# Two modulation words of a dense stage placed behind the first router's logits

## The edit

The tenth word A10 goes from between Qt3 and SigN to between L0 and T1, where the eleventh word A11 stood; A11 goes behind L1. The load order follows: A10's unit is now loaded behind the two units of the output projection. The number of units that Bh1 gives back goes from two to one; A10 gives back its own slot. A10's result now goes to PSUM bank 5 as A11's did, beside it.

```diff
-                "Bh0 Qt3 A10 SigN Qv3 Bh1 Bn L0 A11 T1 L1"
+                "Bh0 Qt3 SigN Qv3 Bh1 Bn L0 A10 T1 L1 A11"
```

## The program it belongs to

```python
c_act = jax.nn.silu(c)
mod = c_act @ w_ada[l] + b_ada[l]          # 1024 -> 6 * 1024
sh1, sc1, g1, sh2, sc2, g2 = jnp.split(mod, 6, axis=-1)
...
# first block, around the change
mixed = (gate_nsa * (o_nsa @ w_br_nsa) + gate_hg * (o_hg @ w_br_hg))
x = x + mixed @ w_out
x = x + hier_moe(rmsnorm(x, ffn_norm), w_grp, b_grp, w_rtr, b_rtr, w_gate, w_up, w_down)
```

## Where the time went without the edit

| what | value |
|---|---|
| median of three runs | 1891.49 us (1890.41 to 1892.83) |
| span of the profiled execution (its own time is not listed apart from the runs above) | 1888.2 us |
| TensorE busy | 1603.2 us, 85% |
| VectorE, ScalarE busy | 451.1 us, 254.9 us |
| moved by DMA | 683.76 MB, 362 GB/s on the mean |

### Profiler output for the unedited kernel

How to read it: one execution, slowest core, us unless ns; L and a number is a source line. 1 busy time by engine, 2 the same in 40 slices (tenths; PEclk the granted TensorE clock), 3 DMA queues, 4 the chain that set the end, 5 groups by cost and what they waited for, 6 DMA issues and landing times. The chain is left out here.

```text
span 1888.2 us, 23754 instructions
## 1 busy us (share of the span) xinstructions
PE 1603.2 (85%) x9872; PEld 778.1 (41%) x9872; DVE 451.1 (24%) x751; ACT 254.9 (13%) x466; POOL 115.8 (6%) x267
## 2 busy tenths in 40 slices
PE   7999998676656768698899999889998899988897
PEld 6665545333323334474533333333333333333333
DVE  2632313110101101596422122121221212211122
ACT  3224222000000001214310000000000000000001
POOL 0030000793000000000000000000000000000000
PEclk9999998887788888898799999999999999999999
DMA  9656866999999999723588999999999999999995
GB/s 328 220 197 253 271 248 206 426 427 428 428 428 428 428 428 426 247 89 146 235 345 365 428 428 428 428 428 428 428 428 428 427 428 428 428 428 428 428 428 219
DMA packets 90559, 683.76 MB, mean 362 GB/s; under 512 B 18135, under 2 KB 21384, under 8 KB 53640
## 3 DMA queue, kind: packets, MB, share of 16 engines
q1 hardware_dynamic: 86466, 678.20, 87.3%
q10 hardware_dynamic: 4038, 4.79, 0.8%
HBM read 681.91 MB, written 1.05 MB: 362 GB/s over the span
## 5 line engine op out<-in xcount | busy, mean ns | idle before, releaser
L1430 PE MATMUL ps<-ring,hT 128*64 128x512 f32 x2048 | 466.3, 612 | 57.7 <-DMA ring<-in_w_dram 57.6
L1430 PEld LDWEIGHTS ps<-ring,hT 128*64 128x64 f32 x2048 | 159.4, 140 | 361.8 <-issue 360.1
L1425 PE MATMUL ps<-ring,hT 128*32 128x256 f32 x2048 | 161.6, 481 | 96.1 <-DMA ring<-in_w_up_dram 61.9
L1473 PE MATMUL ps<-ring,Wp 128*64 128x512 f32 x992 | 216.3, 594 | 14.3 <-ACT Wp L1514 14.3
L1425 PEld LDWEIGHTS ps<-ring,hT 128*32 128x32 f32 x2048 | 81.5, 133 | 177.1 <-issue 123.5
L1473 PEld LDWEIGHTS ps<-ring,Wp 128*64 128x64 f32 x992 | 69.9, 137 | 150.9 <-issue 133.0
L1564 DVE TENSOR_SCALAR Wp<-ps 128x1024 f32<-128x1024 f32 x16 | 19.6, 1225 | 462.9 <-PE ps L1430 462.9
L1507 ACT ACTIVATE mod<-Wp 128x1024 f32<-128x1024 f32 x16 | 17.0, 1061 | 794.9 <-DVE Wp L1564 794.9
L1002 PE MATMUL ps<-ring,hT 128*128 128x512 f32 (+1 forms) x288 | 120.8, 573 | 0.0
L1469 PE MATMUL ps<-ring,m_hidT 128*32 128x512 f32 x480 | 68.3, 720 | 31.0 <-DMA ring<-in_w_down_dram 31.0
L1002 PEld LDWEIGHTS ps<-ring,hT 128*128 128x128 f32 x288 | 53.4, 190 | 57.4 <-issue 55.8
(11 more groups left out here) (459 smaller groups left out, 1427.7 us busy)
## 6 DMA issues: line engine op xcount, KB each, us to landing
ring<-in_w_dram SPq DMA_DIRECT2D x190, 2048.0 KB, 17.1
ring<-in_w_gate_dram SPq DMA_DIRECT2D x32, 2048.0 KB, 19.2
ring<-in_w_up_dram SPq DMA_DIRECT2D x32, 2048.0 KB, 19.9
ring<-in_w_down_dram SPq DMA_DIRECT2D x30, 2048.0 KB, 21.2
ring<-in_w_in_dram SPq DMA_DIRECT2D x14, 2048.0 KB, 16.4
ring<-in_w_ada_dram SPq DMA_DIRECT2D x12, 2048.0 KB, 11.1
ring<-in_w_out_dram SPq DMA_DIRECT2D x4, 2048.0 KB, 16.6
Wp<-in_w_down_dram SPq DMA_DIRECT2D x2, 2048.0 KB, 11.0
```

What stands on the lines that cost most here:

```text
L1425: ins = nt.matmul(ps[r:r + 32, u // 2, c:c + 256], xgT[:, t, x:x + 32], w[:, 512 * t:512 * t + 512].rearrange("q (p b s) -> q b p s", b=2, ...
L1430: ins = nt.matmul(ps[64 * e:64 * e + 64, b, :], xgT[:, 2 * u + t, 64 * e:64 * e + 64], w[:, c:c + 512], start=False, stop=u == 3 and t == ...
L1473: ins = nt.matmul(ps[r, C0 + h, :], hidT[:, 4 * u + t, r], w[:, c:c + 512], start=u == 0 and t == 0, stop=4 * u + t == FT - 1, tile_positi ...
```

## Forecast, written ahead of the run

The prediction took the mixture to be bound by weight loads, with DMA full at 427 GB/s. One more unit, 4.9 us less about 0.5 for holes, gave 1891.5 + 4.4 = 1895.9 us, range 1891.8 to 1898.6.

## Timing with the edit

Change in run time: +0.28%.

| | before | after |
|---|---|---|
| median of ten runs each | 1890.13 us (1888.77 to 1892.83) | 1895.16 us (1892.64 to 1897.3) |
| ratio after to before | | 1.0028, 95% interval 1.0019 to 1.0036 |
| span of the profiled execution | 1888.2 us | 1894.7 us |
| the profiled execution itself | not listed apart | 1896.45 us |
| moved by DMA | 683.76 MB | 683.76 MB |

The changed kernel is slower by 5.0 us on the medians, 0.27%. The ratios in this document stand as recorded, each with its interval; they are not quotients of the two medians and differ from these by up to 0.0005. The profiled execution of after lies 1.3 us above its own median; the spans of the two profiled executions differ by 6.5 us, more than the medians.

A forecast was written before the change was run, and what follows sets the result against it.

The forecast's parts named there:

- The word's removal frees nothing: First dense stage's tail: removing the tenth word's 1.95 us leaves a hole; the next product waits for ScalarE's 1.94 us eviction.
- The eleventh word runs in idle time: Hand-over to the first mixture: the moved eleventh word runs in TensorE's idle time behind the second tile's logits.
- One unit more is 4.9 us, less 0.5 for holes: DMA ring at 297 us: four expert units left, not three; one 2 MB unit costs 4.9 us, transfer holes save about 0.5.
- The mixture's stream hands the delay on: First mixture: weight loads fill DMA at 427 GB/s from 400 to 500 us; its next weights queue behind the extra unit.
- the eleventh word keeps the clock up and the mixture starts 3 us earlier: Hand-over: TensorE's clock stays up, the extra unit vanishes in transfer holes behind 312 us; 1888.5 us, no separate chance given.

The follow-up runs named there:

- the hole filled: Changed kernel plus 64 unread TensorE instructions of the tenth word's shape between last transposes and last attention product: 1895.42 us against 1889.81 for before, ratio 1.0025.

## Afterwards

### Why the prediction was right

The forecast was 1895.9 us, 4.4 us more than the 1891.49 us of the three runs then known; measured were 1895.16 us, 5.0 us more than the 1890.13 us of before in the ten runs beside it. That the two absolute times agree within 0.8 us is partly luck: the three runs of before lay 1.4 us above the ten, and the difference was forecast 0.6 us too small.

**Main cause.** All weights pass through a ring of six slots, and a load waits until a slot is given back. The moved tenth word (A10) gives its slot back some 55 us later (a load goes out on it at 303.56 us; before, at 247.87), so one 2 MB expert unit that the DMA engines used to fetch at 265 us, while they had nothing else, is now fetched behind 299 us, where the DMA engines are already busy and one unit more delays the mixture. Shown from both sides: the order of before with only that slot held longer took 1894.43 us against 1889.81 (ratio 1.0025, 1.0016 to 1.0034), and the changed order with the eleventh word made to need no ring unit, so that no expert unit is delayed, took 1891.17 us against 1890.97 (ratio 1.0001, 0.9992 to 1.0010).

**"The word's removal frees nothing": right.** The attention product behind the old place waits for ScalarE's eviction of the transposed probabilities. With the word gone, TensorE stood idle for 2.03 us and the product began no earlier. A kernel in which seven eighths of the word's products were left out, in the old place, took 0.9992 of the time of before (0.9983 to 1.0001).

**"The eleventh word runs in idle time": right for TensorE, and by luck for the whole.** It was read from TensorE's idle time alone, and left out the slot that the word holds. With the eleventh word (A11) alone moved, the kernel took 1892.17 us against 1889.81 (ratio 1.0016, 1.0006 to 1.0025): the last unit's credit then came when the DMA had run dry, and 308 to 312 us moved 0.46 MB. That this gap is the whole cost was not tried by itself. In the changed kernel a fourth unit covers the gap (442 and 426 GB/s in these four us), so the late credit is hidden by the loss that the tenth word causes.

**"One unit more is 4.9 us, less 0.5 for holes": right in size, and the way it acts is in the queue.** Small loads of the next stage are issued behind the expert units on the same queue. The load that holds the sync engine took 8.12 us in place of 3.52; in the order of before with one slot held longer 8.39, with two 13.28. In the changed order with no unit for the eleventh word it took 1.74; it was issued 1.9 us later than before and was through at the same 315.3 us. Only when it is through can the mixture's next loads go out, 330.87 us in place of 324.10. The Trainium skill, "DMA: Bandwidth & Descriptors", section "Queues, rings and completion order", says that on each DMA engine the descriptors of a queue are consumed in ring order; the trace agrees, with the small vectors landing behind the longer stream, at 323.08 us in place of 316.06. In the queue one unit more cost 4.60 to 4.89 us, nearly the whole 4.9. Whether holes hid the other 0.5 us is open: the times, 4.6 and 5.0 us, have intervals of some 3 to 7 us.

**"The mixture's stream hands the delay on": right.** From 400 to 500 us the stream moves 427 GB/s before and after, and the mixture's last scatter begins 6.64 us later in a pair of executions whose spans differ by 6.5 us; 2.4 us of that were there before the expert units were through.

**The rival, "the eleventh word keeps the clock up and the mixture starts 3 us earlier": fell.** The clock was 0.50 through most of the mixture's gather in both traces (6.40 us before, 5.83 after), and the first expert products began at 323.64 us in place of 319.22, behind the late small vectors.

**What the prediction left out.** It did not price TensorE's clock behind the hole. In the profiled execution after, the granted clock was 0.50 from 240 to 243 us and the attention product behind the hole took 3.54 us in place of 1.94, which is 1.6 us of that pair's 6.5. A further 0.84 us was there before the change acts. Over the runs no such price shows: with the same hole of 2.03 us and no unit for the eleventh word, the time was that of before within 0.1% (interval -1.5 to 1.9 us), and in the one execution that was profiled the clock stayed at 1.00 there. A price under 2 us on the mean stays open.

### What to carry to other kernels

In a kernel whose loads go through a ring in order of use, moving a step also moves the moment at which its slot comes free: count how many units are left to fetch when the bandwidth-bound stage begins, before and after. Work taken out of a wait saved nothing here, while a slot that comes free after the last idle stretch of the DMA cost about its whole load, 4.6 to 5.0 us for 2 MB. Small loads that shared a queue with large ones paid for the large ones too, and so did whatever was issued behind them.

### What the runs showed of the hardware that was not expected

TensorE's clock fell at different places in kernels of nearly the same order. In the changed kernel it was 0.50 behind a hole of 2.03 us and 1.00 in both words at 301 and 307 us (1.95 and 1.96 us). With the hole filled it was 1.00 there and 0.50 in both words; the first took 3.41 us though TensorE had stood idle for only 0.30 us in the ten before it. With the hole open and no unit for the eleventh word, it was 1.00 behind the hole and again 0.50 in both words (3.39 and 3.60 us):

```profile
299.33 3.39 PE L974 MATMUL ps<-ring,cwide 128*32 128x128 f32 x64
...
306.48 3.60 PE L974 MATMUL ps<-hn,cwide 128*32 128x128 f32 x64
```

The two levels are 1.2 and 2.4 GHz. The Trainium skill, "TensorE: Matmul & The Clock Gate", Part 1, says that how many products run at the low level at a kernel's start differs from run to run of the same kernel; here the place differed between kernels, each profiled once, and no run shows it for one kernel. A step that one trace shows at half clock is therefore no evidence of the change's price: in these runs the medians did not follow it.

A load of 128 KB in small pieces held the issuing engine for 1.74 to 13.28 us, by how much still lay ahead of it in its queue. In these runs an issue was not free of the queue's backlog.
